# Expert weights with consecutive rows in each partition, and transposes that read every eighth column

## The edit

The three expert weights are read with consecutive rows in one partition: partition p of gate and up holds rows 8p to 8p+7, of down rows 2p and 2p+1, where it held rows p, p+128, and so on. In the buffer the gate weights of a partition now lie together, and the up weights behind them, so that each of the three transfers has 8 KB in a row for each partition, in DRAM and in the buffer. So that the products pair the same rows, the transposes and `first_rows` take columns k, k+8, k+16, ... of the rows, and columns j, j+2, ... of the activated result. The gate and up products read their 512 columns as two runs of 256.

```diff
+        def every(ap, k, n):
+            return ap.rearrange("p (q n) -> p n q", n=n)[:, k, :]
 ...
-            return (w[:, 0:4096].rearrange("p (k g f) -> p k g f", k=KT, g=2),
+            return (w[:, 0:4096].rearrange("p (g k f) -> p k g f", k=KT, g=2),
                     w[:, 4096:6144].rearrange("p (j d) -> p j d", j=2))
 ...
-        w_g = a["moe_w_gate"].rearrange("l e (k p) f -> l e p k f", p=P)
-        w_u = a["moe_w_up"].rearrange("l e (k p) f -> l e p k f", p=P)
-        w_d = a["moe_w_down"].rearrange("l e (k p) d -> l e p k d", p=P)
+        w_g = a["moe_w_gate"].rearrange("l e (p k) f -> l e p k f", p=P)
+        w_u = a["moe_w_up"].rearrange("l e (p k) f -> l e p k f", p=P)
+        w_d = a["moe_w_down"].rearrange("l e (p k) d -> l e p k d", p=P)
 ...
                 def first_rows(k):
-                        mm = mmul(banks(0, 2)[:, tile_cols(k)], h2_tile[t][:, tile_cols(k)], pick_first[:, t, :],
+                        mm = mmul(banks(0, 2)[:, tile_cols(k)], every(h2_tile[t], k, KT), pick_first[:, t, :],
 ...
                 def gathered_T(e):
-                        mm = tpose(banks(0, 2)[:, tile_cols(k)], xg[:, e.par, tile_cols(k)], ident[:])
+                        mm = tpose(banks(0, 2)[:, tile_cols(k)], every(xg[:, e.par, :], k, KT), ident[:])
 ...
                 def gate_up(e):
-                        mm = mmul(bank[2][:], xgT[:, e.par, k, :], expert_w(e.buf)[0][:, k].rearrange("p g f -> p (g f)"),
+                        mm = mmul(bank[2].rearrange("p (g f) -> p g f", g=2), xgT[:, e.par, k, :], expert_w(e.buf)[0][:, k],
 ...
                 def act_T(e):
-                        mm = tpose(bank[3][:, tile_cols(j)], gact[:, e.par, tile_cols(j)], ident[:])
+                        mm = tpose(bank[3][:, tile_cols(j)], every(gact[:, e.par, :], j, 2), ident[:])
```

More of the change, by code:

```diff
@@ L550, in overflow @@
                             for k in range(KT):
-                                mm = nc.tensor.transpose(banks(0, 2)[:, tile_cols(k)], xg[:, 0, tile_cols(k)], ident[:])
+                                mm = nc.tensor.transpose(banks(0, 2)[:, tile_cols(k)], every(xg[:, 0, :], k, KT), ident[:])
                             mm.then_inc(S(f"ov_pe{l}"), 1)
@@ L554, in overflow @@
                             for k in range(KT):
-                                mm = nc.tensor.matmul(bank[2], xgT[:, 0, k, :], gu[:, k].rearrange("p g f -> p (g f)"),
+                                mm = nc.tensor.matmul(bank[2].rearrange("p (g f) -> p g f", g=2), xgT[:, 0, k, :], gu[:, k],
                                                       start=(k == 0), stop=(k == KT - 1))
@@ L559, in overflow @@
                             for j in range(2):
-                                mm = nc.tensor.transpose(bank[3][:, tile_cols(j)], gact[:, 0, tile_cols(j)], ident[:])
+                                mm = nc.tensor.transpose(bank[3][:, tile_cols(j)], every(gact[:, 0, :], j, 2), ident[:])
                             mm.then_inc(S(f"ov_pe{l}"), 1)
```

## The computation

```python
def grouped_moe(h, w_router, router_bias, w_gate, w_up, w_down):
    x = h.reshape(B * T, D)                      # 640 x 1024
    ...                                          # gate: two experts per token, weights in gate (n, e)
    a = jnp.einsum('nd,edf->nef', x, w_gate)     # w_gate, w_up: (16, 1024, 256)
    u = jnp.einsum('nd,edf->nef', x, w_up)
    act = jax.nn.silu(a) * u * gate[..., None].astype(x.dtype)
    return jnp.einsum('nef,efd->nd', act, w_down).reshape(B, T, D)   # w_down: (16, 256, 1024)
```

## Where the time went without the edit

| what | before |
| --- | --- |
| time, median of three runs (lowest to highest) | 1727.51 us (1726.78 to 1727.74) |
| the profiled execution: its time, its span | 1725.89 us, 1723.9 us |
| TensorE busy (products), weight loads | 1661.4 us (96%), 936.2 us (54%) |
| VectorE, ScalarE, GpSimd busy | 714.4, 262.1, 182.6 us |
| granted TensorE clock, mean | 0.993 |
| DMA: packets, bytes, under 2 KB | 172546, 274.23 MB, 121295 |
| issue of one down load on SyncE, min/median/max | 1.32 / 3.85 / 8.64 us |
| gate, up, down load: issue to landing, median | 8.9, 13.3, 15.4 us |

### Profiler output for the unedited kernel

The page is one execution under the profiler, slowest core; times in us unless marked ns, Lnnn a source line. Parts: engine busy times, 40 slices in busy tenths (PEclk is TensorE's granted clock), DMA queues, the critical chain, the costliest instruction groups (busy, mean ns, idle before and its releaser), DMA issues.

```text
span 1723.9 us, 17356 instructions
## 1 busy us (share of the span) xinstructions
PE 1661.4 (96%) x6332; PEld 936.2 (54%) x6332; DVE 714.4 (41%) x1188; ACT 262.1 (15%) x558; POOL 182.6 (11%) x280
## 2 busy tenths in 40 slices
PE   4999999999999999999999999899999999999996
PEld 3864474644756447564356444355566665554442
DVE  2325643256333653335655333232444444533234
ACT  5000000000000000000022111042233231111111
POOL 2000100011000110001101222111000000022222
PEclk9999999999999999999999999999999999999999
DMA  9532462014610155101494999770011014489994
GB/s 332 206 146 98 153 233 84 14 49 147 244 60 0 49 190 211 49 0 53 167 356 168 332 342 335 262 222 1 4 25 25 8 40 156 167 291 335 334 324 151
DMA packets 172546, 274.23 MB, mean 159 GB/s; under 512 B 26299, under 2 KB 121295, under 8 KB 167368
## 3 DMA queue, kind: packets, MB, share of 16 engines
q1 hardware_dynamic: 158088, 236.26, 39.6%
q0 software_dynamic: 8960, 26.71, 5.6%
q10 hardware_dynamic: 5440, 10.49, 1.7%
HBM read 245.91 MB, written 33.37 MB: 162 GB/s over the span
## 4 chain that ended last, share of the span: by engine, by line
PE 87%; DMA 4%; DVE 3%; SPq 3%; issue 2%; ACT 1%; POOL 0%; POOLq 0%; DVEq 0%; ACTq 0%
PE banks L1119 11%; PE banks L1195 11%; PE banks L1390 10%; PE banks L1094 8%; PE banks L1407 5%; PE banks L1522 4%; PE banks L1656 4%; PE banks L1191 3%; PE banks L1263 3%; PE banks L1273 2%; PE banks L1251 2%; PE banks L1598 2%; PE banks L1476 2%; DMA wr<-in_moe_w_down 2%; PE banks L975 2%; PE banks L1564 2%
## 5 line engine op out<-in xcount | busy, mean ns | idle before, releaser
L1390 PE MATMUL banks<-wr,arena 128*128 128x512 f32 x512 | 225.8, 593 | 4.0 <-DMA wr<-in_moe_w_down 3.3
L1195 PE MATMUL banks<-wr 128*128 128x512 f32 x432 | 191.4, 593 | 0.0
L1119 PE MATMUL banks<-wr 128*128 128x256 f32 x768 | 170.8, 381 | 0.0
L1119 PEld LDWEIGHTS banks<-wr 128*128 128x128 f32 x768 | 146.4, 192 | 22.9 <-issue 3.6
L1390 PEld LDWEIGHTS banks<-wr,arena 128*128 128x128 f32 x512 | 94.9, 190 | 112.3 <-issue 112.1
L1094 PE MATMUL banks<-wr,arena 128*128 128x512 f32 x320 | 142.8, 601 | 1.3 <-ACT arena L1763 1.3
L1195 PEld LDWEIGHTS banks<-wr 128*128 128x128 f32 x432 | 80.1, 190 | 91.2 <-issue 91.2
L1407 PE MATMUL banks<-wr,arena 128*128 128x512 f32 x256 | 115.4, 593 | 0.9 <-ACT arena L1879 0.9
L1094 PEld LDWEIGHTS banks<-wr,arena 128*128 128x128 f32 x320 | 60.4, 193 | 72.0 <-issue 71.7
L908 POOL DMA_INDIRECT acc_dram<-arena,put_ids x30 | 58.1, 1936 | 259.1 <-DVE arena L2441 242.7
L2426 DVE SCALAR_TENSOR_TENSOR arena<-banks,slot_w,arena 128x256 f32<-128x256 f32 x32 | 15.5, 484 | 163.3 <-ACT arena L1875 163.3
(11 more groups left out here) (324 smaller groups left out, 2149.7 us busy)
## 6 DMA issues: line engine op xcount, KB each, us to landing
wr<-in_w_ada SPq DMA_DIRECT2D x24, 2048.0 KB, 7.6
wr<-in_moe_w_gate SPq DMA_DIRECT2D x32, 1024.0 KB, 8.9
wr<-in_moe_w_up SPq DMA_DIRECT2D x32, 1024.0 KB, 13.3
wr<-in_moe_w_down SPq DMA_DIRECT2D x32, 1024.0 KB, 15.4
wr<-in_ret_w_in SPq DMA_DIRECT2D x12, 2048.0 KB, 14.1
wr<-in_ret_w_in SPq DMA_DIRECT2D x8, 1024.0 KB, 11.1
wr<-in_ret_w_out SPq DMA_DIRECT2D x4, 2048.0 KB, 7.6
arena<-mod_rows_dram SPq DMA_DIRECT2D x14, 512.0 KB, 7.0
```

The lines of the kernel that those rows point to most:

```text
L1119: mm = mmul(dst[:, r * 256:r * 256 + 256], lhs, rhs, start=(start and r == 0 and k == 0), stop=(k == 3), skip_group_check=True)
L1195: mm = mmul(dst, X[X_OF[p]][:, k, cols], W[p][:, k, :], start=(k == 0 and p not in ("P2", "P7", "P3")), stop=(k == 3), skip_group_check=True)
L1390: mm = mmul(bank[2][:], xgT[:, e.par, k, :], expert_w(e.buf)[0][:, k].rearrange("p g f -> p (g f)"), start=(k == 0), stop=(k == KT - 1))
```

## Expected

TensorE was taken to set the pace in the expert loop, with DMA queues nearly full but rarely reaching it. Sum: 1727.5 - 3.3 (waits) - 0.2 (weight loads) = 1724.0 us, range 1719 to 1757 us.

## Measured

The kernel now needs 0.89% more time.

The kernel after takes 1743.31 us (median of four runs, 1740.08 to 1743.37) beside 1727.39 us before: a ratio of 1.0089, 95% interval 1.0077 to 1.0101. That is 15.9 us slower, where 3.5 us less was forecast.

What follows compares the result with a forecast made beforehand.

Steps and rivals of the forecast that it cites:

- I take the wider step to be free: Transposes of gathered rows (240) and activations (64), 160 selection passes: strided reads add nothing; called an assumption.
- the load overlaps the pass before: First expert's selection passes: each has a weight load of 192 ns that runs during the preceding pass.
- The way to the other side: 32-byte step doubles passes: 240 transposes add 26 us, 160 selection passes up to 18; about 1768 us; slower: chance 0.34.
- 3.5 us gained: Expert loop: TensorE's waits for expert weights go, 3.3 us at most, plus 0.2 us of weight loads behind them.

## Afterwards

### Why the prediction was wrong

**The main cause.** The kernel became slower because the 160 selection passes for the first experts of the two layers (`first_rows`, 80 a layer) went from 113 to 240 ns, 9.9 us per layer and 19.8 us in all. They multiply token rows by a 0/1 matrix, with the rows as the stationary operand, and the change made them read every eighth column. Their weight loads went from 192 to 335 ns and now set the pace: they are busy for 38.5 of the 39.6 us that these products take, at a granted clock of 1.00 before and after. With these reads alone put back to neighbouring columns (and the first expert's weight rows with them) the kernel took 1722.8 us (after the change: 1743.3); with these reads alone changed in the old kernel it took 1746.4 us (old kernel beside it: 1726.8).

**"I take the wider step to be free."** This is the step that failed, and it failed for one of the three places it was used for: the selection, not the transposes of gathered rows or of activations. The prediction named it an assumption, since no row of before that it had read held such a read, and put the term at nothing in the sum. For the selection it was worth 19.8 us, six times the gain. The prediction saw that the load overlaps the pass before, and did not ask how much room was left. The trace of before has loads of 192 ns over passes spaced 113 ns apart, busy for 18.3 of the 19.4 us of that line: loads and passes run side by side with nothing to spare. There a longer load, now 335 ns, shows in full.

**A doubled pass would add 26 us in the transposes and up to 18 us in the selection.** The way to the other side was seen, but as one thing for all reads at a step of 32 bytes, ending at 1768 us. The selection's part was a little larger than priced (127 ns a pass, not 113), and the transposes' part did not come: eight transposes took 0.89 us after, 0.87 us before. Their loads grew from 141 to 190 ns, no longer than the 192 ns with which the selection still ran at 113 ns a pass; the 30 experts' transposes took 31.5 us in all, 31.1 before. With ordinary products of the same operand at the same step in their place, it was 3.68 us per expert (16 passes of 230 ns for the 8 of 111) with loads of 332 ns, so it is the kind of instruction that spared them.

**3.5 us gained, as the waits for expert weights go.** This came true as a part. The waits (3.3 us in all) are gone from the trace after, the issue of a down load fell from 3.85 to 0.38 us (medians), and with the selection put back the kernel was 4.0 us faster than before (ratio 0.9977, interval 0.9968 to 0.9987).

**What the step costs, and when.** The load of an ordinary product jumps from 196 to 329 ns between a step of 8 and of 16 bytes: the selection's passes took 113 ns at neighbouring columns, 119 ns at every second, 235 ns at every fourth and 240 ns at every eighth. The Trainium skill's page "Advanced Engine Details and Errata", section "Memory Cachelines", says that at least two accesses must fall into one 16-byte line for the memory's latency to be absorbed. The trace agrees for ordinary products: two 4-byte elements per line ran at 119 ns, one per line at 235 and 240 ns. The transposes show no such jump: their loads took 198 ns with two elements per line and 190 ns with one. And the slow load costs only what cannot hide: with the gate and up products of the second layer given the same step, their 429 ns passes nearly kept their time (16 of them 6.98 us, 6.87 without the step) and the kernel took 1743.0 us, where it had taken 1743.3. The Trainium skill's page "TensorE: Matmul & The Clock Gate", section "Step-by-step: what each phase is for", says that the next tile's weights load while this tile's product runs; that run agrees, with loads of up to 338 ns behind these passes.

### What to carry to other kernels

Before a stationary operand is read with a step, compare its load with the spacing of the passes: where an ordinary 32-bit product loads 128 columns for only 128 moving columns (those of the other operand), the load had no room, and a step of 16 or 32 bytes doubled the time (113 to 235 and 240 ns); behind 512 moving columns it was almost free (6.87 to 6.98 us for 16 passes), and so it was for transposes (0.87 to 0.89 us for eight). A layout that asks for strided reads can be kept for nearly everything and given up where it hurts: with the first expert of each layer alone loaded in the old row order, the kernel kept the gain of 4.0 us and was spared the loss of 19.8. A faster load is worth only the waits that the slow one caused on the chain, here 3.3 us, however much its own issue time falls (3.85 to 0.38 us for a down load).

### What the runs showed of the hardware

- A strided transpose's load grew by 57 ns at a step of two (141 to 198 ns) and by 49 ns at a step of eight (141 to 190 ns), where an ordinary product's load grew by 4 ns at two and by 143 ns at eight. Why the two differ stays open.
- With 8 KB pieces GpSimd's scatters into DRAM landed later (median 10.5 us from issue, 9.1 before), and GpSimd's next scatter now waits mostly for the last one (193.9 us in 23 waits; before, 16.5 us in 2), while the down loads landed earlier (11.8 us in place of 15.4). It goes with the pieces and not with the slow selection: 10.4 us with 8 KB pieces and the selection put back, 9.3 us with the old pieces and the slow selection. It did not reach TensorE in the loop: an expert still took 11.42 us. First after, then before (engine, line, what it waits for: us in total, times, longest):

```profile
POOL acc_dram L912 <- DMA acc_dram<-arena,put_ids: 193.9, 23, 8.8
```

```profile
POOL acc_dram L908 <- DMA acc_dram<-arena,put_ids: 16.5, 2, 8.4
```
